# A sixth folded gate pair, with its preparation one column block earlier

### What does this kernel compute?

```python
h = rms_norm(x, norm_g)
q, k, v, z_a, u_b, z_b, g_a, g_b = split(h @ w_in)
attn = windowed_gqa(q, k, v, sink) * silu(z_a)
pool = multiscale_pool(u_b, pool_w, pool_scale) * silu(z_b)
y_a = attn @ w_branch_a
y_b = pool @ w_branch_b
merged = sigmoid(g_a) * y_a + sigmoid(g_b) * y_b
out = rms_norm(x + merged @ w_out, final_norm_g)
```

### What was edited?

FOLD goes from 3 to 2, so column blocks 2 to 7 are folded (six pairs, five before), and the token sums are prepared during blocks 0 and 1. The first three token pieces are asked for ahead of the weight tile ga 2 (two of them ahead of gb 2 before, the third ahead of ab 2), the fourth ahead of ab 2. ScalarE scales four chunks, then does the tanh of ga 1, then scales the other four; t1 waits for the first four chunks only. The first folded block has its own order on ScalarE and VectorE: all copies of products stand ahead of merge_hi there, and S3 is split in the preparation. In the later blocks copy_product(j, 0, 1) moves ahead of merge_hi(j - 1).

```diff
@@ -61,7 +61,7 @@
 
 
 
-FOLD = 3
+FOLD = 2
 NF = KD - FOLD
 OPERANDS = ("A11", "S1", "A12", "S2", "a", "S4", "S3", "b", "A22")
 NO = len(OPERANDS)
@@ -116,7 +116,7 @@
          [(NB - 1, 0, T), (NB - 1, T, T + 2 * P), (NB - 1, T + 2 * P, D)]
 BY_ACT = 3 * P
 
-TOKENS_AT = (INDEX[("gb", 2)], INDEX[("gb", 2)], INDEX[("ab", 2)], INDEX[("ga", 3)])
+TOKENS_AT = (INDEX[("ga", 2)],) * 3 + (INDEX[("ab", 2)],)
 RESIDUAL_AT = [INDEX[("ga", 5)] + 2 * m for m in range(NB)]
 
 
@@ -660,14 +660,24 @@
                 ins.then_inc(t_hi_done, 1)
 
             def folded_step(j):
+                operand_hi(j, "b")
                 if j == FOLD:
-                    operand_hi(j, "S3")
-                operand_hi(j, "b")
+                    copy_product(j, 1, 1)
+                    operand_hi(j, "A22")
+                    copy_product(j, 0, 1)
+                    operand_hi(j + 1, "A11")
+                    operand_hi(j + 1, "S1")
+                    merge_hi(j - 1)
+                    operand_hi(j + 1, "A12")
+                    operand_hi(j + 1, "S2")
+                    operand_hi(j + 1, "a")
+                    operand_hi(j + 1, "S4")
+                    operand_hi(j + 1, "S3")
+                    return
                 copy_product(j, 0, 0)
                 operand_hi(j, "A22")
-                if j > FOLD:
-                    folded_tanh(j - 1, 0)
-                    folded_tanh(j - 1, 1)
+                folded_tanh(j - 1, 0)
+                folded_tanh(j - 1, 1)
                 if j == KD - 1:
                     copy_product(j, 1, 1)
                     merge_hi(j - 1)
@@ -683,8 +693,8 @@
                 operand_hi(j + 1, "A11")
                 copy_product(j, 1, 1)
                 operand_hi(j + 1, "S1")
+                copy_product(j, 0, 1)
                 merge_hi(j - 1)
-                copy_product(j, 0, 1)
                 operand_hi(j + 1, "A12")
                 operand_hi(j + 1, "S2")
                 operand_hi(j + 1, "a")
@@ -910,24 +920,26 @@
             finish(STEPS[-1], True)
             attention_hi(NB - 1)
             finish(GATE_TILES[:2], True)
-            for t in GATE_TILES[2:GATE_TILES.index(("gb", FOLD - 2))]:
-                finish([t], True)
-            finish([("gb", FOLD - 2)], True)
-            for k in range(KD):
+            split(INDEX[("ga", FOLD - 1)] + AHEAD)
+            for k in range(4):
                 scale_tokens(k)
-            finish([("ab", FOLD - 2)], True)
+            gate_tanh(("ga", FOLD - 1))
+            operand_hi(FOLD, "A11")
+            for k in range(4, KD):
+                scale_tokens(k)
             t_hi(1)
-            operand_hi(FOLD, "A11")
             operand_hi(FOLD, "S1")
-            gate_tanh(("ga", FOLD - 1))
             t_hi(3)
-            t_hi(2)
             operand_hi(FOLD, "A12")
             operand_hi(FOLD, "S2")
+            merge_hi(FOLD - 2)
+            t_hi(2)
             gate_tanh(("gb", FOLD - 1))
-            t_hi(4)
             operand_hi(FOLD, "a")
             operand_hi(FOLD, "S4")
+            operand_hi(FOLD, "S3")
+            copy_product(FOLD, 0, 0)
+            t_hi(4)
             for j in range(FOLD, KD):
                 folded_step(j)
             for i in range(SPLITS, len(OUT_TILES)):
@@ -990,9 +1002,10 @@
             def t_make(i):
 
                 if i == 1:
-                    dve.wait_ge(tokens_done, KD)
+                    dve.wait_ge(tokens_done, 4)
                     nc.vector.tensor_tensor(t1, t3, t1, ALU.subtract).then_inc(t_made, 1)
                 if i == 3:
+                    dve.wait_ge(tokens_done, KD)
                     nc.vector.tensor_tensor(t3, t2, t3, ALU.subtract).then_inc(t_made, 1)
                 if i == 2:
                     dve.wait_ge(t_made, 1)
@@ -1048,10 +1061,24 @@
                                             ALU.mult).then_inc(win_read, 1)
 
             def folded_step(j):
-                if j > FOLD:
-                    folded_output(j - 1, "gb first")
-                else:
-                    operand_lo(j, "S3")
+                if j == FOLD:
+                    operand_lo(j, "b")
+                    operand_lo(j, "A22")
+                    folded_output(j, "ga first")
+                    weight_sums(j + 1)
+                    operand_lo(j + 1, "A11")
+                    folded_output(j, "ga second")
+                    folded_output(j, "gb second")
+                    operand_lo(j + 1, "S1")
+                    merge_f(j - 1)
+                    operand_lo(j + 1, "A12")
+                    merge_lo(j - 1)
+                    operand_lo(j + 1, "S2")
+                    operand_lo(j + 1, "a")
+                    operand_lo(j + 1, "S4")
+                    operand_lo(j + 1, "S3")
+                    return
+                folded_output(j - 1, "gb first")
                 operand_lo(j, "b")
                 if j < KD - 1:
                     weight_sums(j + 1)
@@ -1423,25 +1450,27 @@
             finish(STEPS[-1])
             gate_mixed(NG - 1)
             finish(GATE_TILES[:2])
-            for t in GATE_TILES[2:GATE_TILES.index(("ab", FOLD - 2)) + 1]:
+            for t in GATE_TILES[2:GATE_TILES.index(("ga", FOLD - 1)) + 1]:
                 finish([t])
+            operand_lo(FOLD, "A11")
             t_make(1)
+            weight_sums(FOLD)
             t_make(3)
+            operand_lo(FOLD, "S1")
+            merge_f(FOLD - 2)
             t_make(2)
-            read_dense(("ga", FOLD - 1))
-            weight_sums(FOLD)
+            merge_lo(FOLD - 2)
             t_lo(1)
-            operand_lo(FOLD, "A11")
-            operand_lo(FOLD, "S1")
-            t_lo(3)
-            t_make(4)
             read_dense(("gb", FOLD - 1))
-            t_lo(2)
             operand_lo(FOLD, "A12")
             operand_lo(FOLD, "S2")
+            t_lo(3)
+            t_lo(2)
+            operand_lo(FOLD, "a")
+            t_make(4)
+            operand_lo(FOLD, "S4")
+            operand_lo(FOLD, "S3")
             t_lo(4)
-            operand_lo(FOLD, "a")
-            operand_lo(FOLD, "S4")
             for j in range(FOLD, KD):
                 folded_step(j)
             for i in range(SPLITS, len(OUT_TILES)):
```

### What does the profiler show before the change?

The page is one execution under the profiler, slowest core; times in us unless marked ns, Lnnn a source line. Parts: engine busy times, 40 slices in busy tenths (PEclk is TensorE's granted clock), DMA queues, the critical chain, the costliest instruction groups (busy, mean ns, idle before and its releaser), DMA issues.

```text
span 337.4 us, 4854 instructions; the slowest of 8 cores (335.4 to 337.4 us)
## 1 busy us (share of the span) xinstructions
PE 325.4 (96%) x1786; PEld 278.6 (83%) x1786; DVE 245.3 (73%) x431; ACT 187.4 (56%) x355; POOL 46.5 (14%) x46
## 2 busy tenths in 40 slices
PE   6999999999999999999999999899999999999992
PEld 2788878889898998988788889799989899888882
DVE  1698289667888989988756499999797865613445
ACT  4697297335778878776642756355545453311222
POOL 2003100000206348065410000000000000000010
PEclk9999999999999999999999999999999999999998
DMA  6945213130110031202197212266060426300113
GB/s 158 318 161 241 62 66 134 61 123 11 62 58 6 12 124 62 72 8 107 73 264 285 76 63 62 68 244 210 40 250 17 174 77 237 124 0 0 58 69 124
DMA packets 13207, 36.79 MB, mean 109 GB/s; under 512 B 1664, under 2 KB 3328, under 8 KB 13184
## 3 DMA queue, kind: packets, MB, share of 16 engines
q1 hardware_dynamic: 12896, 36.29, 31.8%
q10 hardware_dynamic: 288, 0.20, 0.2%
HBM read 34.38 MB, written 2.10 MB: 108 GB/s over the span
## 4 chain that ended last, share of the span: by engine, by line
PE 81%; DVE 9%; issue 3%; DMA 2%; ACT 1%; SPq 1%; POOLq 0%; POOL 0%; ACTq 0%; DVEq 0%
PE bank L1472 18%; PE bank L1474 18%; PE bank L1473 18%; PE bank L1626 4%; PE bank L1628 4%; PE bank L1629 4%; PE bank L1594 3%; DMA arena_f<-in_x_t 2%; PE bank L1505 2%; PE bank L1579 2%; PE bank L1607 2%; PE bank L1606 2%; PE bank L1581 2%; DVE w_lo L969 1%; PE bank L1507 1%
## 5 line engine op out<-in xcount | busy, mean ns | idle before, releaser
L1472 PE MATMUL bank<-h_hi,w_hi 128*128 128x512 f32 (+1 forms) x208 | 76.2, 366 | 0.1
L1473 PE MATMUL bank<-h_lo,w_hi 128*128 128x512 f32 (+1 forms) x208 | 75.2, 361 | 0.0
L1474 PE MATMUL bank<-h_hi,w_lo 128*128 128x512 f32 (+1 forms) x208 | 75.1, 361 | 0.0
L960 DVE TENSOR_TENSOR w_lo<-raw,w_hi 128x1024 fp32r<-128x1024 f32 (+1 forms) x36 | 44.3, 1241 | 23.3 <-ACT w_hi L610 23.3
L1472 PEld LDWEIGHTS bank<-h_hi,w_hi 128*128 128x128 f32 x208 | 39.2, 188 | 6.5 <-DVE w_lo L960 0.8
L1474 PEld LDWEIGHTS bank<-h_hi,w_lo 128*128 128x128 f32 x208 | 39.2, 188 | 6.5
L610 ACT ACTIVATE w_hi<-raw 128x1024 fp32r<-128x1024 f32 (+1 forms) x36 | 34.4, 967 | 17.6 <-PE bank L1474 14.9
L1473 PEld LDWEIGHTS bank<-h_lo,w_hi 128*128 128x128 f32 x208 | 39.2, 188 | 5.5
L1626 PE MATMUL bank<-h_hi,w_hi 128*128 128x256 f32 x120 | 33.9, 282 | 0.0
L1629 PE MATMUL bank<-h_hi,w_lo 128*128 128x256 f32 x120 | 33.8, 281 | 0.0
L1628 PE MATMUL bank<-h_lo,w_hi 128*128 128x256 f32 x120 | 33.8, 281 | 0.0
(11 more groups left out here) (176 smaller groups left out, 703.3 us busy)
## 6 DMA issues: line engine op xcount, KB each, us to landing
raw<-in_w_in SPq DMA_DIRECT2D x31, 512.0 KB, 4.3
raw<-in_w_ab SPq DMA_DIRECT2D x8, 512.0 KB, 4.1
raw<-in_w_out SPq DMA_DIRECT2D x8, 512.0 KB, 4.4
arena_f<-in_x_t SPq DMA_DIRECT2D x8, 384.0 KB, 9.4
arena_f<-in_x_t SPq DMA_DIRECT2D x4, 512.0 KB, 9.2
arena_f<-in_x SPq DMA_DIRECT2D x4, 512.0 KB, 5.7
out<-arena_f SPq DMA_DIRECT2D x6, 256.0 KB, 2.1
raw<-in_w_in SPq DMA_DIRECT2D x8, 128.0 KB, 8.0
```

The lines of the kernel that those rows point to most:

```text
L960: nc.vector.tensor_tensor(w_lo[:, tile_slot(t), 0:n], raw[:, w % RAWS, 0:n], w_hi[:, tile_slot(t), 0:n].bitcast(F32), ALU.subtract).then_i ...
L1472: nc.tensor.matmul(dst, a[0], b[0], start=start, stop=False)
L1473: nc.tensor.matmul(dst, a[0], b[1], start=False, stop=False)
L1474: return nc.tensor.matmul(dst, a[1], b[0], start=False, stop=stop)
```

### How fast was the old version?

| what | value |
|---|---|
| timed runs | 340.0, 352.57, 340.81 us; median 340.81 |
| profiled execution | 339.61 us, span of its slowest core 337.4 us |
| PE / DVE / ACT busy | 325.4 (96%) / 245.3 (73%) / 187.4 (56%) us |
| chain that ended last | PE 81%, DVE 9%, issue 3% |
| L1472, L1473, L1474 (dense and branch passes) | 18% of the chain each |
| L1626, L1628, L1629 (folded products) | 4% of the chain each |
| token pieces, in_x_t x4, 512 KB | 9.2 us to landing (median) |
| longest wait of PE from 150 to 290 us | 1.6 us, once: L1626 for ACT L633 |

### What was predicted before the run?

TensorE was taken to bound the kernel where the change acts; 1.18 us less work plus 1.60 us of closed gap gave 2.8 us off 340.4, so 337.6 us, range 336.2 to 340.3.

### Did it help?

The kernel needs nearly the same time, 0.49% less.

The changed kernel takes 338.96 us in the median of 20 runs, the kernel before 340.72 us in as many. The ratio is 0.9951, 95% interval 0.9939 to 0.9963: 1.8 us faster by the medians, where 2.8 us were forecast. The profiled execution took 340.23 us; its slowest core has a span of 338.1 us, and over the eight cores the spans run from 334.2 to 338.1 us (mean 335.5; before 335.4 to 337.4, mean 336.4). From their first folded matmul to their last matmul all eight cores take the same, 139.55 to 139.73 us; they differ in what lies ahead of it. Core 0 is the longest since it came to the first folded block at 191.75, the other seven at 187.90 to 190.21. In the first 20 us, where the change does nothing, its granted clock had fallen to 0.53 (14 to 16 us) after a wait of 2.1 us.

A forecast was written before the change was run, and what follows sets the result against it.

The forecast's parts named there:

- Less work for TensorE: Column block 2: dense pair with branch products 16.80 us, settled folded block 15.62 us, so a sixth folded pair removes 1.18 us.
- The gap before the first S3 product: First folded block: TensorE's 1.60 us wait for a ScalarE product copy behind the previous block's merge should go.
- The preparation a block earlier: Before the first folded block: needed at 189.68, not 206.48; fourth piece at 181.5, six VectorE operations, ready about 189.
- The way to the other side: First folded block: fourth token piece or VectorE queue some 4 us late, TensorE waits, gain eaten, about 342 us.

### Why the direction was right and a third of the forecast gain did not come

The time was forecast at 337.6 us, 2.8 below before, and measured at 338.96, 1.8 below (ratio 0.9951, 0.9939 to 0.9963). The main cause of what was measured: the sixth folded pair saves about 1.2 us of TensorE's work, and the transition from dense to folded blocks, which lost 2.0 us before, still loses 1.7 us, because VectorE's list runs behind there. With nothing but VectorE's merge of the previous block moved up in the first folded block of the changed kernel, the 1.7 us were gone and the kernel took 337.38 us (0.9912). S3 and A22 below are the sixth and the seventh product of a folded block; A22 writes the bank that VectorE reads for the second half of the gate gb (its operation "second half of gb").

- Less work for TensorE (forecast 1.18 us): right. On the eight cores a dense block takes 16.73 to 16.81 us and a settled folded one 15.55, so 1.18 to 1.26. The 15.62 used in the forecast was not quite the settled length: it starts at an A22 product whose second matmul came 0.22 us after its first, where 0.12 is usual.
- The gap before the first S3 product (forecast: 1.60 us gone, and worth as much): the step that failed. The gap did go, but the changed kernel waits 1.40 us before A22 in the block behind it, and its transition gained 0.3 us in place of 1.60. A wait is worth its length only when nothing else is late behind it. In the kernel before, VectorE wrote the second half of gb at 222.09 to 222.50, and the A22 product that needs it began at 222.56. That row was in the trace: VectorE had no slack there. With the copy alone moved up, in the kernel before, S3 started on time, A22 waited 1.87 us, and the kernel took 341.34 us against 340.5: no gain. With VectorE's two second halves moved ahead of the next block's operands as well, it took 338.6 us: 1.9 us of gain, where 1.60 had been forecast for the gap.
- Copies ahead of the merge in the later blocks: no effect on the time. With that part of the change put back in the changed kernel, the wait stood at S3 (1.20 us) and no longer at A22 (1.40 us), and the kernel took 338.4 us, ratio 0.9951 as with it.
- The preparation a block earlier (forecast: just in time, about 189 against 189.68): it was not close. The second four chunks were scaled from 177.00 on, without a wait for the fourth piece, and VectorE had read the last dense gate by 188.6, while TensorE of the same core came to the first folded block at 191.75. No core waited there. More operations than the six counted stood in VectorE's list, but the token pieces came sooner than the 9.2 us from before said: 4.3 to 5.4 us on this core.
- The way to the other side (the in-order VectorE queue late, TensorE waiting for it) was the right mechanism in the wrong block: it came in the second folded block, not at the first, it was not the fourth token piece that made the list late but its order in the first folded block (2.5 us of standing idle there), and it cost 1.7 us, not 4.

Once TensorE had been named as the engine to keep busy, the forecast looked for its gaps and for what ended them. The Trainium skill says the same in Perfetto Trace Analysis, section Optimization Strategy: find the gaps, see which semaphore blocks, make that dependency start sooner. The trace agrees that this finds the wait; the run with the copy alone moved up shows that its length (1.60 us) can be worth nothing.

### What carries over to other kernels?

Before a wait is counted as a gain, follow the waiting engine to its next few dependencies and read how long ahead of need each of them was done: a result that ends 0.06 us before its reader starts became the next wait here. With in-order lists, look first for the place where an engine idles inside a stretch in which it later runs late; an operation that is ready, put into that idle time, took nothing from any other and was worth 1.6 us here, nearly as much as the whole change. And a wait that changes its place with the total unchanged, as with the copy moved up or back, suggests that the cause lies on the engine behind both.

### What did the runs show of the hardware?

In the run with the copy alone moved up in the kernel before, TensorE's granted clock fell to half on four cores after the new wait. Stretches of its core 5 (us, busy time of PE, PEld, DVE, ACT, POOL, granted clock, DMA share, GB/s):

```profile
220.00:224.00 4.00, 2.13 (x13) 1.56 (x12) 3.93 (x8) 1.79 (x3) 0.00 (x0) 1.00 0.73 275
224.00:226.00 2.00, 2.00 (x14) 2.00 (x13) 1.44 (x4) 0.63 (x1) 0.00 (x0) 0.64 0.84 334
226.00:228.00 2.00, 2.00 (x12) 2.00 (x11) 2.00 (x4) 0.39 (x2) 0.00 (x0) 0.51 0.07 29
228.00:230.00 2.00, 2.00 (x18) 2.00 (x18) 1.91 (x4) 2.00 (x5) 0.00 (x0) 1.00 0.00 0
```

The same stretches of its core 0, with the same columns:

```profile
220.00:224.00 4.00, 3.33 (x28) 3.33 (x29) 3.55 (x8) 0.81 (x2) 0.00 (x0) 1.00 0.76 255
224.00:226.00 2.00, 2.00 (x20) 2.00 (x19) 1.97 (x4) 2.00 (x5) 0.00 (x0) 1.00 0.00 0
226.00:228.00 2.00, 2.00 (x19) 2.00 (x18) 2.00 (x4) 1.20 (x3) 0.00 (x0) 1.00 0.14 14
```

On core 5 the matmuls of 256 columns start 0.12 us apart after the wait of 1.87 us, then 0.21 apart from 224.8 to 227.8, then 0.12 again. That is 1.2 GHz in place of 2.4. The Trainium skill (TensorE: Matmul & The Clock Gate, section Part 1: The HAM clock gate) says that the array has these two rates and that recent activity decides between them; the trace agrees on the rates, with 1.00 and 0.51 granted. The lower clock costs 1.5 us: the spacing of the S3 products is 19.15 to 19.25 us on cores 1, 4, 5 and 6, and 17.60 to 17.76 on the other four, which had the same wait at full clock. Cores 1, 5 and 6 are the longest of that run. The other executions of this kernel agree: in each of the 12, three to five cores have a mean granted clock of 0.991 or less, and in the 21 fastest of the 25 executions of the kernel before, none to two have. This explains its being slower than the kernel before by 0.8 us: the four cores that had the same wait at full clock took no longer than the kernel before from column block 2 to the last matmul (141.15 to 141.29 us, before 141.10 to 141.23), and the four with the lower clock took 142.69 to 142.75. Why the clock fell on some cores and not on others stays open. In the changed kernel the wait of 1.40 us left the clock at 1.00 from 200 to 240 us on its cores 0, 3 and 5, and its spacing of 17.20 to 17.30 on all eight leaves no room for such a loss in that execution.
